# Weight loads of two units at a time with rows of 8 KB, and contiguous early loads, in a decoder layer on eight cores

## The chip, the cores and the metric

One Trainium2 chip, the same program on eight cores; each core computes the output rows of 64 of the 512 tokens. There is no exchange between cores: each reads the activations and all weights that it needs from memory itself. The metric is the device time of the slowest core in microseconds (us), the median of several runs.

## What is computed

A hybrid decoder layer in float32, on x of 512 tokens and 1024 channels. The reference, cut to what matters here:

```python
proj = x @ w_in                                       # w_in: 1024 x 4256
q_a, kv_a, k_r, qkv_d, gates = jnp.split(proj, SPLITS, axis=-1)
y_a = mla_attention(q_a, kv_a, k_r, g_q_a, w_uq, g_kv_a, w_ukv) @ w_o_mla
o_b = dilated_attention(qkv_d[:, :, 0], qkv_d[:, :, 1], qkv_d[:, :, 2])
y_b = o_b.reshape(B, S, DIL_WIDTH) @ w_o_dil
g = jax.nn.sigmoid(gates.reshape(B, S, N_BRANCH, D) + b_gate)
mixed = (g[:, :, 0] * y_a + g[:, :, 1] * y_b) @ w_out
h = layer_norm(ALPHA * x + mixed, ln1_g, ln1_b)
f = jnp.square(jax.nn.relu(h @ w_ff1)) @ w_ff2        # 1024 x 4096 and 4096 x 1024
return layer_norm(ALPHA * h + f, ln2_g, ln2_b)
```

Latent attention compresses q to 384 and k, v to 256 channels, and `w_uq`, `w_ukv` (the KV up-projection) expand them to 8 heads. The dilated attention works on 8 heads of 64. Weights and x together are about 64 MB.

## The kernel before

**Units.** The weights are cut into *units* of up to 128 rows (one per SBUF partition) by 1024 columns of float32, 512 KB each. By kind and use: eight `lora` (672 columns: q_a, kv_a, k_r), each with an `x` tile of 512 columns; four `dv` (values of the dilated attention, two row blocks of 512 columns each); eight `dqk` (its queries and keys); three `uq` (768 columns); two `ukv` (keys, values; two row blocks of 512 columns each); sixteen `z` (the gates); eight `o` (both output projections); eight `out`; 32 `ff1` and 32 `ff2`. `UNITS` lists them in order of use, `ORDER` the steps of all engines, in which `MIDDLE`, a list written by hand, interleaves z, ukv and o with attention. Each engine's program walks through `ORDER`.

**Loads.** SyncE (SP) issues every weight load, in the order of `UNITS` (line 404). An x or lora load takes rows straight from the tensor in memory; so do dv, dqk: a row of w_in's first part is 2208 columns long, and a load takes 672, 1024 or 512 columns of each of 128 rows. dv and ukv take two DMAs of 2 KB rows each. z, o, out, ff1 and ff2 are each one contiguous block with rows of 4 KB. A unit lands in one of 20 places of `raw_loads`, or of 24 *late* places, which lie on memory that the attention stage gives back: 4 after dqk ends (`late_raw_loads_of_x`), 12 after ukv.1 is used (`..._of_ring`), 4 and 4 after the two halves of attention (`..._of_values`, `..._of_keys`). The planner at the top (`SLOT`, `BEFORE`) gives every load a place and says what has to be finished before it: a split (below), a unit's last matmul, or the stage for a late place. SP waits in program order, so a load whose place is not free holds up all loads behind it, and the `ln` rows and constants that are issued among them. Each place has one semaphore, `raw_in`.

**Early units** (x, lora, dv, dqk, uq, ukv) are split into a rounded high part and a low rest: ACT copies (line 477), DVE subtracts (line 676), GpSimd copies the core's own columns of x (line 424). TensorE then takes three passes over the parts (lines 889, 894). The split parts lie in a ring of five places (`weight_parts`), and a raw place is free once its unit is split.

**Later units** (z, o, out, ff1, ff2) are read by TensorE as they are, by `rows_1024` (line 938): two matmuls of 512 columns, each of which shows as two records, so four a unit. `landed(u)` makes TensorE wait for the load. After the last ff2 unit follow the statistics of the second layer norm, the normalising and the stores of the output.

Of the kernel before, what the change touches and what calls it, by code (L numbers as in the profile page):

```python
# [25 lines left out]
P = 128  # L26
D, S, DFF = 1024, 512, 4096
# [3 lines left out]
KD, KF = D // P, DFF // P  # L31
# [18 lines left out]
FB = 1024  # L50
NFB = DFF // FB
# [38 lines left out]
UN = {u: n for n, u in enumerate(UNITS)}  # L90
UNIT_W = {"lora": C_DQ, "uq": HEADS * QK}

# [4 lines left out]
LAG = 1  # L97
NRAW, NLATE = 20, 24
LOADS, SPLITS = [], []
for _n, _u in enumerate(UNITS):  # L100
    if _n < KD:
        LOADS.append(("x", _n))
        SPLITS.append(("x", _n))
    LOADS.append(_u)
    if _u in RN:
        SPLITS.append(_u)
LN = {u: n for n, u in enumerate(LOADS)}
SN = {u: n for n, u in enumerate(SPLITS)}
# [10 lines left out]
BY_PLACE = sorted(range(KD), key=place_of)  # L119
# [45 lines left out]

AFTER_X, AFTER_RING, AFTER_VALUES, AFTER_LAST = range(0, 4), range(4, 16), range(16, 20), range(20, NLATE)
SLOT, BEFORE = list(range(NRAW)), [None] * NRAW
for _kind, _n in ORDER:
# [42 lines left out]
def positions(core):  # L211

    order = tokens_of(core)
    return np.concatenate([order, np.ones(P)])[None, :].astype(np.float32)


def layer_kernel(nc, a, out):
    st, early, late_keys = ExitStack(), ExitStack(), ExitStack()
    with st:
        def sb(name, shape, dt=F32, stack=st):  # L220
            return stack.enter_context(nc.sbuf_tensor(name, shape, dt))

# [18 lines left out]
        xt = sb("x_t", [P, KD, 2, S], F32R, early)  # L241
# [31 lines left out]
        rows = sb("rows", [P, 2, S])  # L273
# [24 lines left out]

        raw_in = [sem(f"raw_in{n}") for n in range(NRAW + NLATE)]
        cst_in, cols_in, pos_in, ln_in = sem("cst_in"), sem("cols_in"), sem("pos_in"), sem("ln_in")  # L300
# [22 lines left out]

        w_in = a["w_in"][0]

        def load(u):

            kind, n = u
            rows = slice(n * P, (n + 1) * P)
            if kind == "x":  # L330
                return [(0, a["x_t"][rows, :])]
            if kind == "lora":
                return [(0, w_in[rows, C_Q:C_DQ])]
            if kind == "dqk":
                return [(0, w_in[rows, C_DQ:C_DV])]
            if kind == "ukv":
                return [(k * DW, a["w_ukv"][0][k * P:(k + 1) * P, n * DW:(n + 1) * DW]) for k in range(NKVL)]
            if kind == "dv":
                return [(i * DW, w_in[(2 * n + i) * P:(2 * n + i + 1) * P, C_DV:C_GATE]) for i in range(2)]
            if kind == "z":  # L340
                return [(0, a["w_gate"][n])]
            if kind == "o":
                j = n % PAIRS
                return [(0, a[("w_o_dil", "w_o_mla")[n // PAIRS]][0][j * P:(j + 1) * P, :])]
            if kind == "ff1":
                return [(0, a["w_ff1"][n // KD * KD + BY_PLACE[n % KD]])]
            if kind == "out":
                k = BY_PLACE[n]
                return [(0, a["w_out"][0][k * P:(k + 1) * P, :])]
            name = {"uq": "w_uq", "ff2": "w_ff2"}[kind]  # L350
            return [(0, a[name][0][rows, :])]

# [3 lines left out]

        RAW_COUNT, _count = {}, [0] * (NRAW + NLATE)
        for n, u in enumerate(LOADS):
            _count[SLOT[n]] += 16 * len(load(u))
            RAW_COUNT[u] = _count[SLOT[n]]  # L360

        def raw_place(u):
            slot = SLOT[LN[u]]
            if slot < NRAW:
                return raw[:, slot, :]
            for places, buf in ((AFTER_X, late_x), (AFTER_RING, late_r), (AFTER_VALUES, late_v), (AFTER_LAST, late_k)):
                if slot - NRAW in places:
                    first = (slot - NRAW - places.start) * FB
                    return buf[:, first:first + FB]

        def parts(u):

            src = raw_place(u)
            if u[0] == "x":
                return src[:, 0:S], xt[:, u[1], 0, :], xt[:, u[1], 1, :]
# [10 lines left out]
        @block.sync  # L386
        def _(sp):
            for n, u in enumerate(LOADS):
                if BEFORE[n] in SN:
                    sp.wait_ge(w_low, SN[BEFORE[n]] + 1)  # L390
                    if BEFORE[n][0] == "x":
                        sp.wait_ge(xo_set, BEFORE[n][1] + 1)
                elif BEFORE[n] is not None:
                    sp.wait_ge(unit_done, UN[BEFORE[n]] + 1)
                elif SLOT[n] - NRAW in AFTER_X:
                    sp.wait_ge(unit_done, UN[("dqk", KD - 1)] + 1)
                elif SLOT[n] - NRAW in AFTER_RING:
                    sp.wait_ge(unit_done, UN[("ukv", 1)] + 1)
                elif SLOT[n] - NRAW in AFTER_VALUES:
                    sp.wait_ge(pv_ps, PAIRS)  # L400
                elif SLOT[n] - NRAW in AFTER_LAST:
                    sp.wait_ge(pv_ps, 2 * PAIRS)
                for first, src in load(u):
                    sp.dma_start(raw_place(u)[:, first:first + src.shape[1]], src).then_inc(raw_in[SLOT[n]], 16)  # L404
                if u == ("o", 2 * PAIRS - 1):
# [3 lines left out]
                if u == ("lora", KD - 1):  # L409
                    sp.dma_start(ident[:, :], a["ident"]).then_inc(cst_in, 16)  # L410
                    sp.dma_start(cst[:, :], a["const"]).then_inc(cst_in, 16)
            for c in range(2):
                cs = slice(c * S // 2, (c + 1) * S // 2)
                sp.wait_ge(rows_set, 3 + c)
                sp.dma_start(out[:, cs], rows[0:OWN, 1, cs]).then_inc(out_done, 16)
            sp.wait_ge(out_done, 64)

        @block.gpsimd
        def _(pool):
            def own_rows(k):  # L420
# [44 lines left out]
        def _(act):  # L465
# [410 lines left out]
        def _(pe):  # L876
# [6 lines left out]
            def landed(u):  # L883
                pe.wait_ge(raw_in[SLOT[LN[u]]], RAW_COUNT[u])

# [379 lines left out]
```

## Time and profile before

| | us |
|---|---|
| median of 3 runs | 213.72 |
| lowest, highest | 213.67, 229.95 |
| the profiled execution | 213.18 |
| its span, slowest core (core 6) | 211.4 |
| spans of the eight cores | 208.5 to 211.4 |
| busy in the span: PE, ACT, DVE, GpSimd | 195.5, 74.2, 69.1, 17.5 |

The profile is of one execution, taken on the slowest core unless a row says otherwise. Times count from the first instruction of the core. PE is TensorE, PEld its weight loads, SPq the queue of SyncE. In the windows each row gives the stretch and its length, then for PE, PEld, DVE, ACT and POOL the busy time and the number of instructions, then the granted clock of TensorE (as a share of full speed), the mean busy share of the core's 16 DMA engines, and GB/s. In a timeline a row gives start, duration, engine, line, operation, tiles and count; in brackets stands how long the engine was idle before it, and what ended that. "DMA to landing" is the time from issue until the whole load has arrived. The row of a queue gives packets, MB, and the share of 16 engines' span.

### The profile page before, as it was taken

To read this page: it belongs to the slowest core of one execution; us is meant where nothing else is said; L and a number is where in the kernel's file an instruction comes from. 1 tells how busy PE (TensorE), PEld (TensorE's weight loads), DVE (VectorE), ACT (ScalarE), POOL (GpSimd) and SP (SyncE) were. 2 spreads that over 40 slices of the span, in tenths; PEclk is the share of its full clock that TensorE was granted. 3 is DMA by queue.
4 is the path that set the end of the run, shared out by engine and by line. 5 is a ranking of instruction groups with operands and counts; after the bars stand their busy time and mean duration, and the time that the engine had idled before them with its cause. 6 is when DMAs were issued, how large, how long until landed. Compare 5 with 4: busy or idle time off the path is not lost.

```text
span 211.4 us, 2707 instructions; the slowest of 8 cores (208.5 to 211.4 us)
## 1 busy us (share of the span) xinstructions
PE 195.5 (92%) x1043; PEld 108.3 (51%) x1043; DVE 69.1 (33%) x136; ACT 74.2 (35%) x145; POOL 17.5 (8%) x29
## 2 busy tenths in 40 slices
PE   5899899999999998999999989979999999999760
PEld 1689788899997657433334445323333333332110
DVE  1599364946567024325324121223000000000013
ACT  4577289567471237423232571040121211000000
POOL 1122500000640041200000000000000000000000
PEclk9999999999999999999999999958999999999998
DMA  6999999999999999999999999999999999999601
GB/s 163 248 306 330 308 308 333 336 329 339 331 334 325 332 333 346 317 314 315 340 333 331 346 339 331 324 318 326 352 343 309 340 343 335 302 334 333 221 14 50
DMA packets 20222, 64.52 MB, mean 305 GB/s; under 512 B 2409, under 2 KB 2793, under 8 KB 20210
## 3 DMA queue, kind: packets, MB, share of 16 engines
q1 hardware_dynamic: 19904, 64.21, 92.8%
q10 hardware_dynamic: 306, 0.15, 0.3%
q8 instruction: 8, 0.13, 0.2%
q14 instruction: 4, 0.03, 0.1%
HBM read 64.09 MB, written 0.26 MB: 304 GB/s over the span
## 4 chain that ended last, share of the span: by engine, by line
PE 71%; DMA 14%; SPq 5%; ACT 4%; DVE 3%; issue 2%; DVEq 0%; ACTq 0%
PE bank L938 34%; PE bank L894 20%; DMA late_raw_loads_of_values<-in_w_ff 9%; DMA raw_loads<-in_w_in 5%; SPq L404 5%; PE bank L1082 3%; PE bank L889 3%; PE bank L1092 2%; PE bank L1106 1%; PE bank L1184 1%; PE bank L1148 1%; ACT kv_then_probabilities L561 1%; PE bank L1076 1%; ACT L561 1%; PE bank L1170 1%
## 5 line engine op out<-in xcount | busy, mean ns | idle before, releaser
L676 DVE TENSOR_TENSOR weight_parts<-raw_loads,weight_parts 128x1024 fp32r<-128x1024 f32 (+2 forms) x25 | 27.2, 1106 | 15.1 <-ACT weight_parts L477 14.9
L894 PE MATMUL bank<-weight_parts,x_t 128*128 128x288 f32 (+1 forms) x168 | 30.7, 336 | 0.9 <-DVE weight_parts L676 0.9
L894 PEld LDWEIGHTS bank<-weight_parts,x_t 128*128 128x128 f32 x168 | 27.1, 189 | 3.9 <-DVE weight_parts L676 1.1
L477 ACT ACTIVATE weight_parts<-raw_loads 128x1024 fp32r<-128x1024 f32 (+2 forms) x25 | 23.1, 940 | 11.8 <-DMA raw_loads<-in_w_in 8.5
L807 DVE BATCH_NORM_STATS2 bn_statistics<-bank 128x6 f32<-128x512 f32 x2 | 1.4, 700 | 66.4 <-PE bank L938 66.4
L894 PE MATMUL bank<-x_t,weight_parts 128*128 128x384 f32 x96 | 18.1, 336 | 0.0
L894 PEld LDWEIGHTS bank<-x_t,weight_parts 128*128 128x128 f32 x96 | 17.0, 188 | 0.7
L938 PE MATMUL bank<-raw_loads,hidden_t 128*64 128x512 f32 x60 | 14.8, 605 | 2.3 <-DMA raw_loads<-in_w_ff 2.3
L938 PE MATMUL bank<-raw_loads,x_own 128*64 128x512 f32 x64 | 16.1, 608 | 0.0
L938 PE MATMUL bank<-raw_loads,h_t 128*64 128x512 f32 x68 | 15.1, 594 | 0.0
L595 ACT ACTIVATE deviation<-deviation,eps 128x1 f32<-128x1 f32 x2 | 0.6, 294 | 39.2 <-DVE deviation L814 39.2
L889 PE MATMUL bank<-weight_parts,x_own_parts 128*128 128x384 f32 (+1 forms) x32 | 10.5, 411 | 1.1 <-DVE weight_parts L676 1.1
L938 PE MATMUL bank<-late_raw_loads_of_ring,hidden_t 128*64 128x512 f32 x48 | 10.5, 592 | 0.0
L938 PEld LDWEIGHTS bank<-raw_loads,hidden_t 128*64 128x64 f32 x60 | 3.6, 135 | 12.6 <-DMA raw_loads<-in_w_ff 8.3
L449 POOL TENSOR_SCALAR q_a_then_bias<-distance,attention_constants 128x384 f32<-128x384 f32 x4 | 5.7, 1421 | 50.7 <-PE bank L1015 30.0
L938 PEld LDWEIGHTS bank<-raw_loads,h_t 128*64 128x64 f32 x68 | 4.8, 137 | 9.3 <-issue 9.3
L938 PE MATMUL bank<-late_raw_loads_of_ring,h_t 128*64 128x512 f32 x28 | 8.8, 779 | 0.5 <-issue 0.5
L615 ACT ACTIVATE projection_halves<-bank 128x512 f32<-128x512 f32 x4 | 2.4, 597 | 17.5 <-PE bank L938 17.5
L619 ACT ACTIVATE hidden_t<-bank 128x512 f32<-128x512 f32 x4 | 2.4, 597 | 13.6 <-PE bank L1184 13.6
L938 PEld LDWEIGHTS bank<-raw_loads,x_own 128*64 128x64 f32 x64 | 3.6, 135 | 7.0 <-issue 7.0
L938 PEld LDWEIGHTS bank<-late_raw_loads_of_ring,hidden_t 128*64 128x64 f32 x48 | 3.4, 137 | 6.9 <-issue 6.9
L889 PEld LDWEIGHTS bank<-weight_parts,x_own_parts 128*128 128x128 f32 x32 | 5.6, 197 | 2.5 <-DVE weight_parts L676 2.0
(176 smaller groups left out, 239.0 us busy)
## 6 DMA issues: line engine op xcount, KB each, us to landing
raw_loads<-in_w_ff SPq DMA_DIRECT2D x32, 512.0 KB, 19.2
late_raw_loads_of_ring<-in_w_ff SPq DMA_DIRECT2D x19, 512.0 KB, 18.9
raw_loads<-in_w_gate SPq DMA_DIRECT2D x16, 512.0 KB, 18.2
raw_loads<-in_w_in SPq DMA_DIRECT2D x8, 512.0 KB, 15.6
raw_loads<-in_w_in SPq DMA_DIRECT2D x8, 336.0 KB, 9.5
late_raw_loads_of_ring<-in_w_out SPq DMA_DIRECT2D x5, 512.0 KB, 10.6
late_raw_loads_of_values<-in_w_ff SPq DMA_DIRECT2D x5, 512.0 KB, 18.7
raw_loads<-in_x_t SPq DMA_DIRECT2D x8, 256.0 KB, 9.0
```

The costliest lines, as they stand in the source:

```text
L404: sp.dma_start(raw_place(u)[:, first:first + src.shape[1]], src).then_inc(raw_in[SLOT[n]], 16)
L449: nc.gpsimd.tensor_scalar(bias[:, j % 2, :], distance[:, 0:DKEYS], const("slope")[:, j:j + 1], None, ALU.mult).then_inc(pchain, 1)
L477: ins = nc.scalar.activation(high, src, copy)
L561: nc.scalar.activation(prob[:, n, 0:w], src, ACT.Exp, bias=nm[:, n:n + 1], scale=factor, accum_out=rs[:, n:n + 1]).then_inc(exp_set, 1)
L615: nc.scalar.activation(zraw[:, b % 2, 0:S], bank[6 + b % 2][:, :], ACT.Relu).then_inc(f_read, 1)
L619: nc.scalar.activation(ff[:, b * FT:(b + 1) * FT, :].rearrange("p k n -> p (k n)"), bank[5 - b % 2][:, :], ACT.Square).then_inc(f_set, 1)
L676: nc.vector.tensor_tensor(dst, src, high.bitcast(F32), ALU.subtract).then_inc(signal, 1)
L889: ins = nc.tensor.matmul(out_, stationary, ring[:, slot, s, columns], start=first and s == 0, stop=last and s == 1)
L894: ins = nc.tensor.matmul(out_, stationary(s), moving(m), start=first and n == 0, stop=last and n == 2)
L938: ins = nc.tensor.matmul(acc[c * OWN:(c + 1) * OWN, :], stationary, raw_place(u)[:, c * S:(c + 1) * S], start=first, stop=last, skip_group ...
L1082: ins = nc.tensor.matmul(b[head, 0:w], q[head, j, :], k[head, j, :], start=g < PAIRS, stop=True)
L1092: ins = nc.tensor.transpose(bank[2 + g % 2][:, t * P:(t + 1) * P], prob[:, g % 2, t * P:(t + 1) * P], ident[:, :])
```

## The change

The loads are grouped, and the host lays the weights out in the order of the groups.

- A place now holds 2048 columns (`PAIR`), and there are 10 of them and 12 late ones: the same memory in double pieces (late: 2, 6, 2, 2). `GROUPS` gives each place its load or loads. ukv, z, o, out, ff1 and the first 30 ff2 units come as **one transfer of two units** with rows of 8 KB; the last two ff2 units stay single, in places of their own.
- x with lora, dv, dqk and uq share a place two by two but keep a transfer each, with a semaphore each (`raw_in[slot][i]`).
- The host packs all transfers of a width into one tensor (`xw512`, `xw672`, `w768`, `w1024`, `w2048`), each transfer a contiguous block in order of use. dv and ukv thereby become one DMA where they were two, and no load steps over part of a row any more.
- A place is given back once all units of its group are split or used (`_used`); the load behind waits for the last of them.
- In SP's order ukv now stands ahead of z.0 to z.2.

```diff
-NRAW, NLATE = 20, 24
-LOADS, SPLITS = [], []
+NRAW, NLATE = 10, 12
+PAIR = 2 * FB
...
+GROUPS = [[[("x", k)], [("lora", k)]] for k in range(KD)]
+for _kind, _lo, _hi in (("dv", 0, KD // 2), ("dqk", 0, KD - 2), ("uq", 0, NQL), ("dqk", KD - 2, KD), ("ukv", 0, 2), ("z", 0, 2 * KD),
+                        ("o", 0, 2 * PAIRS), ("out", 0, KD), ("ff1", 0, NFB * KD), ("ff2", 0, KF - 2)):
+    for _n in range(_lo, _hi, 2):
+        _pair = [(_kind, _k) for _k in range(_n, min(_n + 2, _hi))]
+        GROUPS.append([[_u] for _u in _pair] if _kind in ("dv", "dqk", "uq") else [_pair])
+GROUPS += [[[("ff2", _k)]] for _k in range(KF - 2, KF)]
...
-AFTER_X, AFTER_RING, AFTER_VALUES, AFTER_LAST = range(0, 4), range(4, 16), range(16, 20), range(20, NLATE)
+AFTER_X, AFTER_RING, AFTER_VALUES, AFTER_LAST = range(0, 2), range(2, 8), range(8, 10), range(10, NLATE)
...
     if _left is not None:
-        SLOT.append(SLOT[LN[_left]])
-        BEFORE.append(_left)
+        _group = GN[_left]
+        _used[_group] += 1
+        if _used[_group] == sum(len(_transfer) for _transfer in GROUPS[_group]):
+            SLOT.append(SLOT[_group])
+            BEFORE.append(_left)
...
-                for first, src in load(u):
-                    sp.dma_start(raw_place(u)[:, first:first + src.shape[1]], src).then_inc(raw_in[SLOT[n]], 16)
+                for i, (first, width, src) in enumerate(sources(group)):
+                    sp.dma_start(pair_place(SLOT[n])[:, first:first + width], src[:, 0:width]).then_inc(raw_in[SLOT[n]][i], 16)
...
             def landed(u):
-                pe.wait_ge(raw_in[SLOT[LN[u]]], RAW_COUNT[u])
+                pe.wait_ge(*landing(u))
...
+                    row = np.zeros((P, PITCH if width == PAIR else width), np.float32)
+                    row[:, 0:width] = np.concatenate([rows_of(u, x_t) for u in transfer], axis=1)
+                    found.setdefault(name, []).append(row)
```

How SP's program moves at the three places that matter. First the early part, before (a dv or ukv unit is two loads of 128x512):

```order
L404 DMA raw_loads<-in_w_in 128x512 x8
L404 DMA raw_loads<-in_w_in 128x1024 x6
L404 DMA raw_loads<-in_w_uq 128x768 x3
L404 DMA raw_loads<-in_w_in 128x1024 x2
L404 DMA raw_loads<-in_w_gate 128x1024 x3
L404 DMA raw_loads<-in_w_ukv 128x512 x4
L404 DMA raw_loads<-in_w_gate 128x1024 x13
L404 DMA raw_loads<-in_w_o_dil 128x1024 x4
```

And with the change, where the eleven pairs are ukv, eight of z and two of o:

```order
L414 DMA raw_loads<-in_w1024 128x1024 x10
L414 DMA raw_loads<-in_w768 128x768 x3
L414 DMA raw_loads<-in_w1024 128x1024 x2
L414 DMA raw_loads<-in_w2048 128x2048 x11
```

The eight dv loads of 512 columns are four of 1024, in one row with dqk; ukv went ahead of z, and from it on every load is a pair.

The second place is SP around its wait for ukv.1, which stands ahead of the first load into `late_raw_loads_of_ring`. Before:

```order
L408 DMA ln_rows_and_halves<-in_ln 2x640 x4
L404 DMA raw_loads<-in_w_out 128x1024 x3
L404 DMA late_raw_loads_of_ring<-in_w_out 128x1024 x5
L404 DMA late_raw_loads_of_ring<-in_w_ff1 128x1024 x7
L404 DMA raw_loads<-in_w_ff1 128x1024 x12
```

With the change:

```order
L418 DMA ln_rows_and_halves<-in_ln 2x640 x4
L414 DMA raw_loads<-in_w2048 128x2048
L414 DMA late_raw_loads_of_ring<-in_w2048 128x2048 x6
L414 DMA raw_loads<-in_w2048 128x2048 x6
```

Ahead of the wait stood three w_out units; now there are two (one pair), and the third comes behind it. The third place is the end of SP's loads, before:

```order
L404 DMA raw_loads<-in_w_ff2 128x1024 x12
L404 DMA late_raw_loads_of_values<-in_w_ff2 128x1024
L415 DMA out_y<-rows 64x256 x2
```

With the change:

```order
L414 DMA raw_loads<-in_w2048 128x2048 x6
L414 DMA late_raw_loads_of_values<-in_w1024 128x1024 x2
L425 DMA out_y<-rows 64x256 x2
```

Six pairs stand for the twelve units, and the last two units are single loads into two places.

## Rows read from the trace of the kernel before

**Rows 1.** The medians of the two dies.

```profile
die 0 (median of its cores): 210.0 us, clock 0.988
die 1 (median of its cores): 210.0 us, clock 0.989
```

**Rows 2.** The page's slices of the span, core 6: PE in busy tenths, GB/s moved.

```profile
PE   5899899999999998999999989979999999999760
...
GB/s 163 248 306 330 308 308 333 336 329 339 331 334 325 332 333 346 317 314 315 340 333 331 346 339 331 324 318 326 352 343 309 340 343 335 302 334 333 221 14 50
```

**Rows 3.** The chain that ended last, core 6: start us, us, what.

```profile
12.38 11.25 DMA raw_loads<-in_w_in
...
67.15 2.73 PE bank L938 x12
...
185.46 18.05 DMA late_raw_loads_of_values<-in_w_ff
```

**Rows 4.** PE in order of time, core 6, ff2: start us, us, what.

```profile
176.15 2.79 PE L938 MATMUL bank<-raw_loads,hidden_t 128*64 128x512 f32 x12
178.77 10.47 PE L938 MATMUL bank<-late_raw_loads_of_ring,hidden_t 128*64 128x512 f32 x48
189.07 5.53 PE L938 MATMUL bank<-raw_loads,hidden_t 128*64 128x512 f32 x24
195.12 1.08 PE L938 MATMUL bank<-raw_loads,hidden_t 128*64 128x512 f32 x4 [0.52 <-DMA raw_loads<-in_w_ff]
...
203.56 1.08 PE L938 MATMUL bank<-late_raw_loads_of_values,hidden_t 128*64 128x512 f32 x4
```

**Rows 5.** Busy time by stretch, core 6: last two columns DMA share, GB/s.

```profile
25.00:35.00 10.00, 9.14 (x41) 7.43 (x40) 5.34 (x6) 7.66 (x18) 0.00 (x0) 1.00 0.99 316
87.00:88.00 1.00, 1.00 (x5) 0.19 (x4) 0.00 (x0) 0.55 (x1) 0.00 (x0) 1.00 0.84 274
88.00:89.00 1.00, 1.00 (x7) 0.36 (x6) 0.00 (x0) 0.49 (x1) 0.00 (x0) 1.00 0.77 262
92.00:185.00 93.00, 90.86 (x519) 34.99 (x517) 16.45 (x42) 22.88 (x53) 0.00 (x0) 0.96 1.00 329
...
198.00:200.00 2.00, 1.30 (x6) 0.40 (x8) 0.00 (x0) 0.00 (x0) 0.00 (x0) 1.00 0.37 150
200.00:201.00 1.00, 0.85 (x4) 0.00 (x0) 0.00 (x0) 0.00 (x0) 0.00 (x0) 1.00 0.14 57
...
202.00:203.60 1.60, 1.29 (x8) 0.24 (x6) 0.00 (x0) 0.00 (x0) 0.00 (x0) 1.00 0.04 18
```

**Rows 6.** The page's DMA queues: SP's queue.

```profile
q1 hardware_dynamic: 19904, 64.21, 92.8%
```

**Rows 7.** The same microsecond on core 0 (first) and core 1: DMA share, GB/s.

```profile
90.00:91.00 1.00, 1.00 (x8) 0.20 (x4) 0.00 (x0) 0.00 (x0) 0.00 (x0) 1.00 0.85 299
...
90.00:91.00 1.00, 1.00 (x6) 0.33 (x6) 0.97 (x2) 0.00 (x0) 0.00 (x0) 1.00 1.01 414
```

**Rows 8.** PE's waits in the first 26 us, in order of time, core 6.

```profile
10.45 0.62 PE L889 MATMUL bank<-weight_parts,x_own_parts 128*128 128x384 f32 x2 [0.67 <-DVE weight_parts L676]
...
13.08 0.62 PE L889 MATMUL bank<-weight_parts,x_own_parts 128*128 128x384 f32 x2 [0.43 <-DVE weight_parts L676]
...
26.02 16.66 PE L894 MATMUL bank<-weight_parts,x_t 128*128 128x512 f32 x72 [0.86 <-DVE weight_parts L676]
```

**Rows 9.** SP: longest wait; issue after ukv.1; landing of load 1, of that, from 160 us.

```profile
SPq L404 <- PE bank L894: 12.8, 2, 10.7
...
86.94 2.56 SPq L404 DMA_DIRECT2D late_raw_loads_of_ring<-in_w_out  x5
...
DMA to landing us min/median/max: 2.9/2.9/2.9
...
DMA to landing us min/median/max: 8.5/8.5/8.5
...
DMA to landing us min/median/max: 18.8/19.7/20.6
```

More of the change, by code:

```diff
@@ L90 @@
 UN = {u: n for n, u in enumerate(UNITS)}
[L91 removed]
+UNIT_W = {"x": S, "lora": C_DQ, "uq": HEADS * QK}
 RINGED = ("lora", "dv", "dqk", "uq", "ukv")
@@ L297, in layer_kernel @@
         mx, nm, rs, rr = (stat[:, 16 + 2 * n:18 + 2 * n] for n in range(4))
-        raw_in = [sem(f"raw_in{n}") for n in range(NRAW + NLATE)]
+        raw_in = [[sem(f"raw_in{n}_{i}") for i in range(2)] for n in range(NRAW + NLATE)]
         cst_in, cols_in, pos_in, ln_in = sem("cst_in"), sem("cols_in"), sem("pos_in"), sem("ln_in")
@@ L322, in layer_kernel, with sources, pair_place @@
         dchain, pchain = sem("vector_chain"), sem("pool_chain")
[L324 to L351, printed above, removed]
+        TAKEN = {}
+        def sources(group):
+            found = []
+            for transfer in group:
+                name, width = table_of(transfer)
+                n = TAKEN[name] = TAKEN.get(name, -1) + 1
+                found.append((OFFSET[transfer[0]], width, a[name][n]))
+            return found
         def own_tile(buf, tile):
             return buf[:, place_of(tile) * OWN:(place_of(tile) + 1) * OWN]
[L357 to L363, printed above, removed]
+        RAW_COUNT, _count = {}, [[0, 0] for _ in range(NRAW + NLATE)]
+        for n, group in enumerate(GROUPS):
+            for i, transfer in enumerate(group):
+                _count[SLOT[n]][i] += 16
+                for u in transfer:
+                    RAW_COUNT[u] = _count[SLOT[n]][i]
+        def pair_place(slot):
             if slot < NRAW:
@@ L367, in raw_place, with landing @@
                 if slot - NRAW in places:
-                    first = (slot - NRAW - places.start) * FB
-                    return buf[:, first:first + FB]
+                    first = (slot - NRAW - places.start) * PAIR
+                    return buf[:, first:first + PAIR]
+        def raw_place(u):
+            return pair_place(SLOT[GN[u]])[:, OFFSET[u]:OFFSET[u] + UNIT_W.get(u[0], FB)]
+        def landing(u):
+            return raw_in[SLOT[GN[u]]][TRANSFER[u]], RAW_COUNT[u]
         def parts(u):
@@ L387, in _ @@
         def _(sp):
-            for n, u in enumerate(LOADS):
+            for n, group in enumerate(GROUPS):
                 if BEFORE[n] in SN:
                     sp.wait_ge(w_low, SN[BEFORE[n]] + 1)
-                    if BEFORE[n][0] == "x":
+                    if BEFORE[n][0] == "lora":
                         sp.wait_ge(xo_set, BEFORE[n][1] + 1)
@@ L1222, in _, with table_of @@
                     h_rows(n)
-WEIGHTS = ["w_o_mla", "w_o_dil", "w_out", "w_ff2"]
+def table_of(transfer):
+    width = sum(UNIT_W.get(u[0], FB) for u in transfer)
+    return ("xw" if transfer[0][0] in ("x", "lora") else "w") + str(width), width
 def kernel(**inputs):
@@ new lines @@
+    w_uq = np.asarray(inputs["w_uq"])[0].reshape(NQL, P, HEADS, QK)
+    w_uq = np.concatenate([w_uq[..., :NOPE].reshape(NQL, P, HEADS * NOPE), w_uq[..., NOPE:].reshape(NQL, P, HEADS * ROPE)], axis=2)
+    gate = w_in[:, C_GATE:].reshape(KD, P, 2, D).transpose(2, 0, 1, 3).reshape(2 * KD, P, D)
+    w_ff1 = np.asarray(inputs["w_ff1"])[0].reshape(KD, P, NFB, FB)
+    w_o = np.concatenate([np.asarray(inputs[name])[0] for name in ("w_o_dil", "w_o_mla")]).reshape(2 * PAIRS, P, D)
+    w_out, w_ff2 = np.asarray(inputs["w_out"])[0].reshape(KD, P, D), np.asarray(inputs["w_ff2"])[0].reshape(KF, P, D)
@@ new lines, in rows_of @@
+    def rows_of(u, x_t):
+        kind, n = u
+        rows = slice(n * P, (n + 1) * P)
+        if kind == "x":
+            return x_t[rows]
+        if kind == "lora":
+            return w_in[rows, C_Q:C_DQ]
+        if kind == "dv":
+            return np.concatenate([w_in[k * P:(k + 1) * P, C_DV:C_GATE] for k in (2 * n, 2 * n + 1)], axis=1)
+        if kind == "dqk":
+            return w_in[rows, C_DQ:C_DV]
+        if kind == "out":
+            return w_out[BY_PLACE[n]]
+        if kind == "ff1":
+            return w_ff1[BY_PLACE[n % KD], :, n // KD]
+        return {"uq": w_uq, "ukv": w_ukv, "z": gate, "o": w_o, "ff2": w_ff2}[kind][n]
@@ new lines, in tables @@
+    def tables(kinds, x_t=None):
+        found = {}
+        for group in GROUPS:
+            for transfer in group:
+                if (transfer[0][0] in ("x", "lora")) == kinds:
+                    name, width = table_of(transfer)
+                    row = np.zeros((P, PITCH if width == PAIR else width), np.float32)
+                    row[:, 0:width] = np.concatenate([rows_of(u, x_t) for u in transfer], axis=1)
+                    found.setdefault(name, []).append(row)
+        return {name: np.stack(rows) for name, rows in found.items()}
@@ L1245 @@
+    shared.update(tables(False))
     by_place = [np.asarray(inputs[name]).reshape(KD, P)[BY_PLACE] for name in ("ln1_g", "ln1_b")]
@@ L1254 @@
         order = tokens_of(core)
-        own = dict(shared, x_t=np.ascontiguousarray(x[order].T), const=constants(core), pos=positions(core),
+        own = dict(shared, **tables(True, np.ascontiguousarray(x[order].T)), const=constants(core), pos=positions(core),
                    cols=np.ascontiguousarray(np.concatenate(columns + [np.tile(order[:OWN], 2)[None, :]]).T.astype(np.float32)))
```

47 lines of the change are left out of this document (24 added, 23 removed).

## The prediction

> **What bounds the kernel now.** I read the cores first: both dies have the same median, 210.0 us, and nearly the same clock, so the slowest core, core 6 (211.4 us), can stand for all [rows 1]. The slices of the span come next: TensorE (PE) is busy nine tenths or more almost throughout, and the DMA engines move 302 to 352 GB/s from the fourth slice to the fourth from the end [rows 2]. Two resources are full at once, so the share of busy time settles nothing; the chain of waits does. It is an arrival in only two places: an early w_in load that lands 11.25 us after its issue, and the last load of all, issued at 185.46 and landed 18.05 us later, at 203.5 [rows 3]. Between them it is a row of matmuls.
>
> The end is therefore a race between two lines, and I need the distance. *TensorE's line:* twelve ff2 units (x48, four records each) run back to back from 178.77 to 189.07, which is 10.30 / 12 = 0.86 us a unit. ff2 unit 4 starts at 176.15, so with all weights there the 28 units left would end at 176.15 + 28 x 0.86 = 200.2. The last one really ends at 203.56 + 1.08 = 204.6 [rows 4]. TensorE thus has 4.4 us of slack against the loads, and no speed of loading can give more than that at the end. *The loads' line:* from 92 to 185 us the DMA share is 1.00 at 329 GB/s; at the end it falls to 0.37, then 0.14, and 0.04 over the last 1.6 us [rows 5]. One engine of sixteen is a share of 0.06, so at the very end only about one DMA engine still works, and that lagging engine sets the last landing.
>
> **The change part by part.** It turns 96 units (ukv 2, z 16, o 8, out 8, ff1 32, ff2 30) into pairs. That is 96 x 524,288 B = 50.3 MB of the 64.2 MB which SP's queue moves [rows 6], now in rows of 8 KB where they had 4 KB (ukv 2 KB). The bytes are the same, and the instructions of PE, ACT, DVE and GpSimd keep their order.
>
> *Price of a row.* The trace has no load with 8 KB rows, so its rate has to be bounded. Two stretches give a line. From 25 to 35 us, where the w_in loads with 2 KB rows (dv) land, the rate is 316 GB/s; from 92 to 185, with 4 KB rows only, it is 329 [rows 5]. A row then occupies one of sixteen engines for 2048 x 16 / 316 = 103.7 ns, or 4096 x 16 / 329 = 199.2 ns. If a row costs a fixed part and a part by bytes, the fixed part is 2 x 103.7 - 199.2 = 8.2 ns, and one of 8 KB takes 2 x 199.2 - 8.2 = 390.2 ns: 336 GB/s, 2.1% more. For the pairs this is 50.3 MB / 329 = 152.9 us against 149.7, a gain of 3.2 us. The lower bound of the gain is nothing, if the memory and not the engine sets 329 (rival 1). The upper bound comes from one of core 1's best microseconds, 414 GB/s [rows 7]; that would save over 30 us and runs into TensorE at once, so the upper bound is the slack itself. I take 3.2, since it comes from the two stretches nearest in kind.
>
> The Trainium skill (DMA: Bandwidth & Descriptors, "Why small descriptors are slow (HBM only)") speaks against this much: it puts the overhead of a packet at about 3 cycles beside one cycle for each 32 B. As an estimate from that page, 4 KB costs 128 + 3 and 8 KB 256 + 3 cycles, 1.1% less for the same bytes, and the gain on the pairs would be 1.7 us instead of 3.2. No row here shows those cycles.
>
> *Early loads.* dv becomes four loads with 4 KB rows for eight with 2 KB: 2.1 MB at 316 against 329 is 6.6 against 6.4 us, -0.3. lora, dqk and uq keep the width of their rows and only become contiguous. I cost that at 0; the bound is what TensorE waits early on, 0.67 + 0.43 + 0.86 = 2.0 us [rows 8], and +0.5 if another placement in memory is less lucky. In SP's order ukv moves ahead of z, whose first use is only at 67.15 [rows 3]: nothing.
>
> *Slots.* A pair frees its slot when both units are used, so SP gets a place later by one unit. The normal cover is large: a load lands about 19 us after its issue [rows 9]. It is thin at one place. After the third w_out unit SP waits for ukv.1, until 86.94 (its longest wait, 10.7 us, on L894), and the DMA share falls to 0.84 and 0.77 just after [rows 5, 9]. With the change two w_out units instead of three are issued ahead of this wait (the second place shown in the change). One unit less is 0.52 MB / 329 = 1.6 us less cover, so the mean engine will stand idle longer. But the lagging engine has work left: the first load after the wait lands only after 8.5 us [rows 9], far more than a load into empty queues needs (2.9 us for the first one, [rows 9]), so it had some 5 us queued. Less 1.6 for the unit and about 1 for the faster rows, 2 to 3 us remain. I cost the hole at 0, bounds 0 and +1.6. Behind SP's wait stand all later loads, so this is the wait that could eat the gain.
>
> *Wait for a pair.* TensorE now waits for both units of a pair where it runs at the pace of arrivals, only in the last seven units (from 195.12, 0.52 us waited, on) [rows 4]. Units 30 and 31 stay single, so behind the last landing stand the same 1.1 us of matmuls. The pair 28, 29 needs 2 x 0.86 = 1.7 us, the two single units arrive over 2 x 1.6 us; it is done in time: 0.
>
> *Sum.* -3.2 - 0.3 = -3.5 us for the loads' line, 203.5 to 200.0. That is TensorE's own line (200.2), and where two lines meet some waits stay: +0.5. So -3.0 us. The profiled execution took 213.18 (span 211.4 and 1.8 around it), which gives 210.2; the median of the runs is 213.72, 0.5 above, and on that base it is 210.7. I forecast 210.7. A difference under about 2% (4.3 us) is what a measurement of this kernel can't tell from none.
>
> **The rivals.**
> 1. *The rows bring nothing: the memory shared by two cores is the bound.* For it: where core 1 rises to 414, core 0 is at 299, together 713, so one core may take what the other leaves [rows 7]. Against it: the usual sum is 2 x 329 = 658, well below, and the fit of 2 to 4 KB found a cost per row. Then only -0.3 remains: 213.4. The Trainium skill (HBM Reference, specifications) names about 716 GB/s for the pair of cores. The trace agrees in that sum; by that rule 8 KB rows could still gain up to 358 / 329, 9%, before the memory stops them.
> 2. *The rows bring more, and TensorE is the bound.* If fewer and longer reads also cut the stalls on the memory, the loads' line passes TensorE's. 4.4 us at the end, and about 1 of the 2.0 us early, end at 213.7 - 5.4 = 208.3. For it: 713 stands 8% above the usual 658. Against: the DMA share is 1.00 with 4 KB rows already, and the fit gives 2%. The Trainium skill (Perfetto Trace Analysis, on larger DMA sizes) holds that going from 2 KB to 4 or 8 KB can improve throughput dramatically; from 2 to 4 KB this trace shows 316 to 329, which is 4%.
> 3. *Slower: the hole behind ukv.1.* If longer rows give nothing and the lagging engine runs dry after all, the unit less in the queue costs its full 1.6 us: 213.7 + 1.6 = 215.3. It decides once the backlog of the lagging engine at SP's issue is below the 1.6 us taken away. For it: the dip to 0.77. Against: the 8.5 us.
> 4. *The rows are not what they say:* if the DMA hardware cuts 8 KB rows into 4 KB pieces, rows cost what they did, the queue's packets stay near 19,900, and the result is rival 1's, 213.4. It shares rival 1's chance.
>
> **How the numbers follow.** The forecast (209.3 to 212.3) gets 0.46, rivals 1 and 4 together 0.21, rival 2 0.22, rival 3 0.11. Faster by over 2% means below 209.4: all of rival 2 and a little of the forecast's edge, 0.26. Slower by over 2% means above 218; it needs more than rival 3's price, perhaps a bad placement in memory or stalls that grow with the row, 0.06. Within 2%: 0.68. The range reaches down to nearly rival 2's best (208.0) and up past rival 1 (213.9), leaving out most of rival 3 and a deeper early gain.
>
> **What the profile after would show.** Right: on SP's queue 19,904 packets less 94 x 64 for the pairs, 384 for ukv and 512 for dv, so some 13,000 [rows 6]; about 336 GB/s in the long middle stretch at a share of 1.00; the last landing near 200.5; at most a few tenths of a microsecond of waits ahead of the last ff2 units. A dip after ukv.1 deeper than 0.77, with the first landing behind it still at 5 us or more, would bear out the costing of the hole. Wrong: the same 329 GB/s with fewer packets (rival 1); packets unchanged (rival 4); ff2 ending with no wait at all while the DMA stands idle ahead of it (rival 2); a first landing of 3 us after ukv.1 and a later end (rival 3). A new wait of TensorE for loads between 67 and 176 us would fell the argument on slots.

## The result and the profile after

| | before | with the change |
|---|---|---|
| median, us | 213.69 | 210.89 |
| lowest | 212.72 | 210.13 |
| profiled execution; span of its slowest core | 213.18; 211.4 | 211.18; 209.4 |

The ratio to the kernel before is 0.9892, 95% interval 0.9853 to 0.9931: 2.3 us by the ratio (1.5 to 3.1), 2.8 us by the medians, clear of no change and short of 2%. Some executions on this chip are several per cent longer for every kernel; ratios here leave them out, so in some runs below the median says less than the ratio.

First the page of the kernel after, now of core 0, which ended last [against rows 2 and 6]:

```profile
span 209.4 us, 2653 instructions; the slowest of 8 cores (205.5 to 209.4 us)
...
PE   5889999999999999999999998979999999997570
...
DMA  5999999999999999579999999999999999999911
GB/s 149 245 332 297 348 342 335 273 336 343 343 335 357 330 344 334 203 224 297 316 322 358 311 372 330 343 360 338 347 352 340 358 343 354 335 310 302 344 73 50
...
q1 hardware_dynamic: 12128, 64.20, 91.5%
```

The packets of SP's queue fell from 19,904 to 12,128 at the same bytes, so 8 KB rows are real packets of 8 KB. The prediction had counted down to some 13,000; the 864 that it missed are 54 x 16, as each of the 54 loads that are gone also had 16 small packets (e7, with three loads more than the change, has 12,560: 3 x (128 + 16) more). Most slices now lie above 330 GB/s. But the seventeenth and eighteenth, at 203 and 224, show the other half of the story. The windows of core 0 take it apart (last two columns DMA share and GB/s):

```profile
24.00:34.00 10.00, 9.68 (x52) 8.26 (x51) 5.56 (x6) 8.69 (x19) 1.18 (x4) 1.00 1.00 345
84.00:94.00 10.00, 10.00 (x60) 5.45 (x62) 4.29 (x10) 2.97 (x7) 2.27 (x2) 1.00 0.62 209
...
86.00:87.00 1.00, 1.00 (x6) 0.83 (x5) 0.96 (x3) 0.73 (x3) 0.95 (x1) 1.00 0.54 229
87.00:88.00 1.00, 1.00 (x6) 0.57 (x6) 0.16 (x1) 0.24 (x2) 0.00 (x0) 1.00 0.29 123
88.00:89.00 1.00, 1.00 (x6) 0.19 (x4) 0.00 (x0) 0.51 (x1) 0.00 (x0) 1.00 0.04 16
89.00:90.00 1.00, 1.00 (x7) 0.32 (x6) 0.00 (x0) 0.49 (x1) 0.00 (x0) 1.00 0.00 0
90.00:91.00 1.00, 1.00 (x6) 0.20 (x4) 0.00 (x0) 0.00 (x0) 0.00 (x0) 1.00 0.56 164
...
100.00:180.00 80.00, 77.86 (x451) 30.54 (x451) 14.09 (x37) 20.46 (x46) 0.00 (x0) 1.00 0.99 343
...
198.00:200.00 2.00, 0.99 (x6) 0.42 (x8) 0.00 (x0) 0.00 (x0) 0.00 (x0) 1.00 0.90 367
200.00:201.00 1.00, 1.00 (x8) 0.35 (x6) 0.00 (x0) 0.00 (x0) 0.00 (x0) 1.00 0.09 37
```

The same three long windows of the kernel before, on core 6:

```profile
24.00:34.00 10.00, 9.14 (x44) 7.51 (x43) 5.36 (x5) 7.38 (x18) 0.58 (x2) 1.00 0.98 314
84.00:94.00 10.00, 10.00 (x57) 4.63 (x58) 3.34 (x9) 2.72 (x7) 1.88 (x2) 1.00 0.97 318
100.00:180.00 80.00, 77.86 (x437) 29.96 (x435) 13.89 (x36) 19.77 (x44) 0.00 (x0) 0.96 1.00 334
```

Three things are to be seen. The rate rose, to 343 here; the mean of the eight cores' rows from 100 to 180 us is 332.4 before and 342.1 after. The share falls through 0.54 and 0.29 to 0.04 and 0.00: every one of the sixteen engines runs dry. And at the end it drops from 0.90 to 0.09 at once, where on core 6 it had dribbled away over some five microseconds before [rows 5].

SP in order of time, core 0, and below it the time to landing of the load issued at 87.91 and of those issued from 160 to 165 us:

```profile
70.55 0.36 SPq L414 DMA_DIRECT2D raw_loads<-in_w  x1
87.91 4.77 SPq L414 DMA_DIRECT2D late_raw_loads_of_ring<-in_w  x6
...
DMA to landing us min/median/max: 6.8/6.8/6.8
...
DMA to landing us min/median/max: 34.4/34.8/35.5
```

SP has issued its one pair of w_out by 70.9 and then waits for ukv.1 until 87.91. The queues are nearly empty by 88, and it takes until after 90 for bytes to flow again. The long wait is SP's alone: TensorE has no wait for a load between 67 and 176 us on this core, as before. TensorE's end, core 0 [against rows 4]:

```profile
176.04 10.47 PE L948 MATMUL bank<-late_raw_loads_of_ring,hidden_t 128*64 128x512 f32 x48
186.34 5.32 PE L948 MATMUL bank<-raw_loads,hidden_t 128*64 128x512 f32 x24
192.74 1.94 PE L948 MATMUL bank<-raw_loads,hidden_t 128*64 128x512 f32 x8 [1.08 <-DMA raw_loads<-in_w]
195.93 1.94 PE L948 MATMUL bank<-raw_loads,hidden_t 128*64 128x512 f32 x8 [1.26 <-DMA raw_loads<-in_w]
199.01 1.94 PE L948 MATMUL bank<-raw_loads,hidden_t 128*64 128x512 f32 x8 [1.14 <-DMA raw_loads<-in_w]
200.77 1.89 PE L948 MATMUL bank<-late_raw_loads_of_values,hidden_t 128*64 128x512 f32 x8
```

The pace is 0.86 us a unit as before (10.30 for twelve), and the waits come ahead of pairs (x8 is two units): 1.08, 1.26 and 1.14, together 3.5 us, where the prediction allowed a few tenths of a microsecond. The loads' line is still the bound on this core.

### The profile page after: what moved, and what is told of

It reads as the page before. It is cut to its first block, busy times and chain, and to the rows that moved or that the text cites. A ratio compares the mean times of both kernels' runs of the same rounds, so it can differ in the third digit from the quotient of the medians.

```text
span 209.4 us, 2653 instructions; the slowest of 8 cores (205.5 to 209.4 us)
## 1 busy us (share of the span) xinstructions
PE 193.0 (92%) x1043; PEld 109.2 (52%) x1043; DVE 69.0 (33%) x136; ACT 74.3 (36%) x145; POOL 17.1 (8%) x29
## 3 DMA queue, kind: packets, MB, share of 16 engines
q1 hardware_dynamic: 12128, 64.20, 91.5%
## 4 chain that ended last, share of the span: by engine, by line
PE 62%; DMA 23%; SPq 5%; ACT 4%; DVE 3%; issue 2%; DVEq 0%; ACTq 0%
PE bank L948 26%; DMA raw_loads<-in_w 23%; PE bank L904 20%; SPq L414 4%; PE bank L1092 3%; PE bank L899 3%; PE bank L1102 2%; PE bank L1116 1%; PE bank L1158 1%; ACT kv_then_probabilities L571 1%; PE bank L1086 1%; ACT L571 1%; DVE weight_parts L686 1%; PE bank L1137 1%; PE bank L1194 1%
## 5 line engine op out<-in xcount | busy, mean ns | idle before, releaser
L904 PE MATMUL bank<-weight_parts,x_t 128*128 128x288 f32 (+1 forms) x168 | 31.9, 346 | 0.3 <-DVE weight_parts L686 0.3
L904 PEld LDWEIGHTS bank<-weight_parts,x_t 128*128 128x128 f32 x168 | 28.3, 198 | 3.3 <-DVE weight_parts L686 0.5
L948 PE MATMUL bank<-raw_loads,hidden_t 128*64 128x512 f32 x56 | 13.1, 599 | 3.5 <-DMA raw_loads<-in_w 3.5
L948 PE MATMUL bank<-raw_loads,h_t 128*64 128x512 f32 x72 | 16.0, 593 | 0.0
L948 PEld LDWEIGHTS bank<-raw_loads,hidden_t 128*64 128x64 f32 x56 | 3.7, 136 | 11.9 <-issue 7.4
L787 DVE RECIPROCAL row_statistics<-row_statistics 128x1 f32<-128x1 f32 x8 | 1.3, 162 | 15.9 <-ACT kv_then_probabilities L571 15.9
```

Of the source, the lines that this page charges most:

```text
L904: ins = nc.tensor.matmul(out_, stationary(s), moving(m), start=first and n == 0, stop=last and n == 2)
L948: ins = nc.tensor.matmul(acc[c * OWN:(c + 1) * OWN, :], stationary, raw_place(u)[:, c * S:(c + 1) * S], start=first, stop=last, skip_group ...
```

## The experiments

Two questions were left: what makes the rate, and whether the hole after ukv.1 costs anything at the end. Edits are to the changed kernel unless said otherwise; ratios are to the kernel before on the same chip. The chip of e1 to e4 granted TensorE less (see the last section): there the kernel before took 217.3 us, on the others 213.7 to 214.7. Absolute times are therefore compared within a chip only, and ratios across chips with care.

**e1, single loads of 4 KB rows.**

```diff
-        GROUPS.append([[_u] for _u in _pair] if _kind in ("dv", "dqk", "uq") else [_pair])
+        GROUPS.append([[_u] for _u in _pair])
```

> The changed kernel with its pairs of places and contiguous blocks, but every unit its own load with rows of 4 KB and its own semaphore. Theory A (the length of a row sets the rate: 8 KB rows give 338 GB/s from 92 to 180 us, 4 KB rows gave 331): the rate falls to 330-332 GB/s. The hole after ukv.1 stays, as two w_out units still stand ahead of SP's wait, a little shallower (1.5 to 2.5 us of DMA time lost). The last landing comes 2 us later, about 213 us, no better than the kernel before. Rival B (contiguous blocks and one tensor for all give the rate, not the row): 337-339 GB/s stays, 210.5 to 211 us.

Ratio 1.0005 (0.9981 to 1.0029), 217.45 us.

**e2, one load for two units, but rows of 4 KB in memory.**

```diff
+                    if width == PAIR:
+                        dst, src = dst.rearrange("p (u n) -> p u n", u=2), src.rearrange("(u p) n -> p u n", u=2)
...
-                    row[:, 0:width] = np.concatenate([rows_of(u, x_t) for u in transfer], axis=1)
+                    row = np.concatenate([rows_of(u, x_t) for u in transfer], axis=0 if width == PAIR else 1)
```

> One load of 1 MB for two units, as in the change, but each partition's 8 KB come from two rows of 4 KB in memory (two contiguous blocks of 512 KB, one after the other). Theory A: the rate is that of 4 KB rows, 330-332 GB/s, about 213 us, equal to e1. Rival C (half as many DMAs and completions give the rate): 337-339 GB/s and 210.5 to 211 us. About 19,000 packets on SP's queue either way if a row in memory makes a packet.

Ratio 1.005 (1.0021 to 1.0079), 218.42 us. The windows of the two (e1 on core 4, then e2 on core 6), and after them e2's queue:

```profile
84.00:94.00 10.00, 9.44 (x57) 6.64 (x56) 3.76 (x8) 7.00 (x14) 2.25 (x2) 1.00 0.33 103
100.00:180.00 80.00, 77.86 (x448) 30.53 (x448) 16.46 (x42) 21.57 (x51) 0.00 (x0) 0.96 1.00 332
```

```profile
84.00:94.00 10.00, 9.45 (x52) 6.28 (x49) 3.77 (x8) 6.92 (x14) 2.26 (x2) 1.00 0.29 99
100.00:180.00 80.00, 77.87 (x434) 30.06 (x432) 16.46 (x42) 20.71 (x50) 0.00 (x0) 0.92 0.99 331
...
q1 hardware_dynamic: 18272, 64.20, 90.3%
```

Over eight cores both give 332.6 GB/s, the rate of the kernel before (332.4), though both have the contiguous blocks of the change in one tensor, and e2 has the change's number of loads. Rivals B and C fall: in the long stretch it is the length of a row in memory that sets the rate, not contiguity and not the number of loads. The chip is not the cause either, as e3 and e4 below, with 8 KB rows on the same chip, have 337.8 and 339.2. Why e2 took 1.0 us more than e1 at the same rate stays open.

**e3, z.3 ahead of ukv.1.**

```diff
-    exp.0 q_t.0 latent.4 max.1 scale.0 latent.5 exp.1 q_t.1 latent.6 scale.1
+    exp.0 q_t.0 latent.4 max.1 scale.0 latent.5 exp.1 z.3 q_t.1 latent.6 scale.1
     latent.7 ukv.1
-    z.3 p_t.0 z.4 p_copy.0 scores.2 z.5 z.6 max.2 pv.0 p_t.1 z.7 z_end.0 pv_out.0 p_copy.1 exp.2 scores.3 z.8 scale.2
+    p_t.0 z.4 p_copy.0 scores.2 z.5 z.6 max.2 pv.0 p_t.1 z.7 z_end.0 pv_out.0 p_copy.1 exp.2 scores.3 z.8 scale.2
```

> z.3 moves ahead of q_t.1 in the list written by hand, so that the pair z.2, z.3 gives its place back before ukv.1 is done and two pairs of w_out are issued ahead of SP's wait instead of one (four units; the kernel before had three). ukv.1 ends 0 to 0.9 us later. Theory A (the hole in which all 16 DMA engines run dry costs the last landing what it lasts, some 2.5 to 3 us, and hides most of what the faster rows give): the DMA share from 86 to 90 us stays above 0.8 and the last load lands 1.5 to 3 us earlier, up to TensorE's own line, 208 to 209.5 us. Rival D (the hole is free, since the lagging engine kept working and the end is TensorE's): the hole closes and the time stays at 210.5 to 211; the DMA share at the end then dribbles out over 4 to 5 us again as in the kernel before, because nothing lets the lagging engine catch up.

**e4, no w_out queued at all.**

```diff
+                elif n == GN[("out", 0)]:
+                    sp.wait_ge(unit_done, UN[("ukv", 1)] + 1)
```

> The first pair of w_out is put behind SP's wait for ukv.1 too, so that no w_out unit is queued there: two units less of cover (3.2 us at 338 GB/s). Theory A: the hole grows by 3 us and the last landing and the end come about 3 us later, 213.5 to 214. Rival D (the hole is free): within 0.7 us of 210.9.

e3: ratio 0.9892 (0.9858 to 0.9926), 215.19 us. e4: 1.0053 (1.0027 to 1.0079), 218.88 us. Their slowest cores (e3 on core 6, then e4 on core 1):

```profile
84.00:94.00 10.00, 10.00 (x61) 6.95 (x60) 3.75 (x8) 7.02 (x14) 2.25 (x2) 1.00 0.44 160
100.00:180.00 80.00, 77.86 (x440) 30.19 (x439) 16.46 (x42) 21.39 (x50) 0.00 (x0) 0.94 1.00 335
```

```profile
84.00:94.00 10.00, 9.44 (x57) 6.67 (x55) 3.75 (x8) 6.93 (x13) 2.25 (x2) 1.00 0.01 3
100.00:180.00 80.00, 77.85 (x448) 30.38 (x446) 16.46 (x42) 22.06 (x52) 0.00 (x0) 0.97 1.00 338
```

The two have the same rows and nearly the same rates from 100 us on (337.8 and 339.2 GB/s over eight cores) and differ by four w_out units in the queue, which make 3.7 us. The expected share above 0.8 did not come in e3: ukv.1 ended later on this chip, and even four units ran out (the mean share from 84 to 94 is 0.60, against 0.10 in e4). Rival D falls all the same. e1 lies 2.3 us above e3, with slower rows and two units less.

**e5, the change again.**

> The changed kernel once more, unchanged, so that the chip of the runs before (TensorE clock 0.93 instead of 0.99) or of these can be told from the edit. If this chip grants TensorE about 0.93: the hole after ukv.1 starts at the same time and ends later, since ukv.1 ends later, 4 us or more of DMA time lost; ratio to the kernel before 0.985 to 0.995. If it grants 0.99: 0.989 as in the first measurement. Theory A puts it 1% to 1.5% ahead of e1 and e2 (by ratio to the kernel before, which e1 had 1.0005 and e2 1.005); rivals B and C put it level with them.

Ratio 0.9895 (0.9848 to 0.9942): the first result, repeated on a chip with TensorE's clock near 0.99. Only this ratio is used.

**e6, early loads with the old pitch.** lora, dqk and dv again come from w_in, dv as two loads:

```diff
+                if kind == "lora":
+                    found.append([(at, width, a["w_in"][rows, C_Q:C_DQ])])
+                elif kind == "dqk":
+                    found.append([(at, width, a["w_in"][rows, C_DQ:C_DV])])
+                elif kind == "dv":
+                    found.append([(at + i * DW, DW, a["w_in"][(2 * k + i) * P:(2 * k + i + 1) * P, C_DV:C_GATE]) for i in range(2)])
```

> The changed kernel with lora, dv and dqk taken from w_in as before: rows with a pitch of 8832 bytes, dv as two loads of 2 KB rows; pairs with 8 KB rows stay. Theory A (the rows of the early loads give their own part): from 25 to 35 us 315-320 GB/s instead of 338-342, TensorE's first dv matmul 0.5 to 1 us later, ukv.1 later by as much, and the end 0.3 to 1 us later than e5. Rival E (early loads don't matter, since they only make the hole after ukv.1 start earlier): the same time as e5 within 0.3 us, and a hole that is shorter by about 0.7 us.

Ratio 0.9916 (0.9872 to 0.996), so 0.4 us above e5 by the middle values and not resolved. Its rows (core 1):

```profile
24.00:34.00 10.00, 9.12 (x46) 7.70 (x46) 4.69 (x4) 5.25 (x7) 1.62 (x4) 1.00 1.02 306
...
84.00:94.00 10.00, 10.00 (x60) 5.35 (x62) 4.19 (x10) 2.89 (x7) 2.27 (x2) 1.00 0.75 253
```

Over eight cores the early rate is 312.1 where the change has 341.5 and the kernel before 316.6, so the layout does set the early rate. Whether it reaches the end is not decided between theory A and rival E. The mean share from 84 to 94 is 0.84, against 0.77 in the first profile of the change; but e7, with contiguous early loads on the same chip as e6, has 0.85, so a hole that shrinks with slower early loads is not shown.

**e7, single loads for the last eight ff2 units; e8, e3 and e7 together.**

```diff
-        GROUPS.append([[_u] for _u in _pair] if _kind in ("dv", "dqk", "uq") else [_pair])
+        GROUPS.append([[_u] for _u in _pair] if _kind in ("dv", "dqk", "uq") or (_kind, _n >= KF - 8) == ("ff2", True) else [_pair])
```

> The last eight ff2 units come as single loads with 4 KB rows instead of the last two only (pairs of places stay). Theory A (in the race at the end a pair makes TensorE wait for its second unit: waits of 1.1 to 1.3 us ahead of three pairs on the slowest core, but the last two single units already decide the end): 0 to 0.5 us faster than e5, waits split into smaller ones with the same sum to the end. Rival F (waiting for a pair costs its full second unit, over 1 us): 1 us faster or more than e5.

> e3 (z.3 ahead of q_t.1) and e7 (last eight ff2 units single) together. Theory A (the hole costs the last landing its length; the pairs' waits cost little): faster than e5 by 1 to 2.5 us, level with e3 by ratio (0.989 there) or 0.1% to 0.3% better, and better than e7 by 1 us or more. Rival D (the hole is free): level with e7.

e7: 0.9892 (0.9835 to 0.9948), level with e5, so the gain of 1 us or more that rival F needs is not seen; the interval is 1.2 us wide to each side. e8: 0.9813 (0.978 to 0.9846), 2.2 us below e7 by the medians (210.24 against 212.41) on the same chip. The two differ in z.3 alone, and in the hole: the share from 84 to 94 is 0.85 in e7 and 0.99 in e8 over eight cores. The rows of the slowest cores (e7 on core 0, then e8 on core 4):

```profile
84.00:94.00 10.00, 10.00 (x58) 4.41 (x56) 3.08 (x8) 3.02 (x7) 1.58 (x2) 1.00 0.79 245
```

```profile
84.00:94.00 10.00, 10.00 (x60) 5.10 (x59) 3.52 (x9) 3.21 (x9) 2.05 (x2) 1.00 0.99 340
```

**e9, e3 with e1's edit; e10, the kernel before with e3's edit; e11 and e12, e3 again.**

> z.3 ahead of q_t.1 as in e3, with every unit its own load of 4 KB rows as in e1: four w_out units ahead of SP's wait, no hole, but the rate of 4 KB rows. Theory A (hole and rate are two separate terms that add up): 332-333 GB/s from 100 to 180 us, a DMA share above 0.8 from 84 to 94, and a time 1.5 to 3 us above e11 (8 KB rows, same list), 0 to 1 us below the kernel before. Rival G (closing the hole alone gives all that e8 gained; longer rows only make the hole): within 0.5 us of e11.

> The kernel before with only z.3 moved ahead of q_t.1: four w_out units ahead of SP's wait instead of three. Theory A: the dip to 0.77-0.84 at 87-89 us goes, worth about 0.4 us of mean DMA time, and the rate stays 332; 0 to 0.7 us below the kernel before. Rival G: it gains 2 us or more without any of the change.

> e3 again, on the chip of these runs: the changed kernel with only z.3 moved (pairs to the end but the last two units). Theory A: 339-341 GB/s from 100 to 180 us, share above 0.9 from 84 to 94, ratio to the kernel before 0.980 to 0.985 if TensorE's clock is near 0.99 and 0.987 to 0.991 if it is near 0.93. If it lies at e8's ratio (0.981), the hole alone and not the single loads at the end made e8.

> e11 once more, in five rounds, since its ratio (0.9745) rests on two undisturbed runs and lies below e8's (0.9813) with the same list and fewer single loads. Theory A: TensorE's own line is the bound with the hole closed (no wait for a load in ff2 on the slowest core, or one of at most 1.3 us), so the ratio is e8's within 0.3%, 0.978 to 0.984 at a clock near 0.99. Rival H (single 4 KB loads at the end cost e8 0.7%): 0.972 to 0.977.

| kernel | hole | rows of the pairs | ratio (95%) |
|---|---|---|---|
| e1, on its slower chip | open | 4 KB, contiguous | 1.0005 (0.9981 to 1.0029) |
| e10 | closed | 4 KB, layout of before | 0.9990 (0.9962 to 1.0019) |
| e9 | closed | 4 KB, contiguous | 0.9879 (0.9841 to 0.9918) |
| the change; e5 | open | 8 KB | 0.9892 (0.9853 to 0.9931); 0.9895 |
| e8 | closed | 8 KB, but 4 KB in the last eight ff2 units | 0.9813 (0.9780 to 0.9846) |
| e12 | closed | 8 KB | 0.9806 (0.9778 to 0.9835) |
| e11 | closed | 8 KB | 0.9745 (0.9687 to 0.9803) |

e11's profile (core 6, slowest) shows the hole gone and the long stretch at 339; below it is the end of ff2, which on this core holds no wait for a load any more:

```profile
84.00:94.00 10.00, 10.00 (x59) 4.96 (x60) 3.20 (x8) 3.55 (x10) 1.71 (x2) 1.00 1.00 341
100.00:180.00 80.00, 77.86 (x439) 30.11 (x437) 13.33 (x34) 19.75 (x44) 0.00 (x0) 0.96 1.00 339
...
178.66 10.47 PE L948 MATMUL bank<-late_raw_loads_of_ring,hidden_t 128*64 128x512 f32 x48
188.96 8.75 PE L948 MATMUL bank<-raw_loads,hidden_t 128*64 128x512 f32 x40
197.54 1.89 PE L948 MATMUL bank<-late_raw_loads_of_values,hidden_t 128*64 128x512 f32 x8
```

e12 does not repeat this in full. On its slowest core, core 0, the hole is gone too, but three waits for pairs are left, 2.9 us in all; its expectation allowed one, of at most 1.3 us:

```profile
84.00:94.00 10.00, 10.00 (x59) 4.88 (x59) 3.13 (x8) 3.62 (x10) 1.64 (x2) 1.00 1.00 342
...
192.10 1.94 PE L948 MATMUL bank<-raw_loads,hidden_t 128*64 128x512 f32 x8 [0.74 <-DMA raw_loads<-in_w]
195.34 1.94 PE L948 MATMUL bank<-raw_loads,hidden_t 128*64 128x512 f32 x8 [1.31 <-DMA raw_loads<-in_w]
198.16 1.94 PE L948 MATMUL bank<-raw_loads,hidden_t 128*64 128x512 f32 x8 [0.88 <-DMA raw_loads<-in_w]
```

e9 against that, on core 3, its slowest:

```profile
84.00:94.00 10.00, 10.00 (x62) 5.46 (x62) 4.16 (x10) 2.74 (x7) 2.25 (x2) 1.00 0.97 311
100.00:180.00 80.00, 77.86 (x451) 30.38 (x450) 13.96 (x36) 19.77 (x44) 0.00 (x0) 1.00 1.00 331
...
PE bank L948 <- DMA raw_loads<-in_w: 4.2, 9, 0.9
```

With the hole closed, 4 KB rows leave 4.2 us of waits for loads on the slowest core, 8 KB rows 2.9 (e12) or none (e11). In time the longer rows are worth 0.7% by e12 against e9, and 1.3% by e11, which ran on e9's chip. Rival G falls on both sides: z.3 alone gives the kernel before nothing (e10), since it hardly had a hole (mean share 0.985), and closing it under the change gives 0.9%. e11's ratio rests on two executions; e12, with five, agrees with e8, so rival H falls and e12's ratio is the one to keep. At 0.9806 it is the fastest version here, ahead of both kernels: 210.09 us beside 214.03.

What e9 has over e10, 1.1%, is larger than I had thought: same row length in the pairs, same rate from 100 to 180 (331.8 and 330.5). They differ in the early loads (341.1 against 313.6 GB/s from 24 to 34 us), in 335.4 against 332.6 from 40 to 80, in ukv's place and in the pairs of places. These were not separated in a kernel without a hole.

## Why the prediction came out as it did

- *The race of two lines.* Borne out, but not to its end. With the hole closed, e11's slowest core ends ff2 with no wait for a load, so TensorE's line is the bound there; in e12 the slowest core still waits 2.9 us, so on that core it is the loads' line.
- *The price of a row.* The size of the rate came out; the fit that gave it did not mean what it said. I had 329 to 336 GB/s, 2.1%. Over eight cores it is 332.4 to 342.1, 2.9%, and over all profiles 330.5 to 332.6 with 4 KB rows and 337.8 to 342.1 with 8 KB, 2.2% in the means. But the stretch from 25 to 35 us is not one of 2 KB rows. On core 6 it moved 3.16 MB in 1035 packets, 114 of them under 512 B; the rest average 3.4 KB, so about four fifths of the bytes came in 4 KB rows, those of dqk with their pitch. From 28 to 34 us, where they average 4 KB, the kernel before runs at 320.6 GB/s and e6 at 318.2 (eight cores); contiguous blocks, also in rows of 4 KB, give 337 to 344 there (the change, e1, e7, e9, e12). What made 316 differ from 329 was mostly the layout, so that 2.1% came near is luck. The estimate from the Trainium skill's figure for packets (DMA: Bandwidth & Descriptors, "Why small descriptors are slow (HBM only)"), 1.1%, was too small: the traces show 2.2%.
- *Early loads.* This term was mis-sized. I priced dv at -0.3 us and contiguity of lora and dqk at 0. The rate from 24 to 34 us went from 316.6 to 341.5 GB/s (335.4 in e7, 335.8 in e12), which for these ten microseconds alone is 0.5 to 0.7 us of DMA time. e9 lies 1.1%, 2.4 us, below e10, but the early loads are only one of the things that differ there.
- *The hole after ukv.1: the step that failed.* "I cost the hole at 0", because the lagging engine was thought to have 2 to 3 us left. It had nothing left: the share fell to 0.00. I had found the place, the 1.6 us of the missing unit and the 1 us of the faster rows, but not the 0.5 to 0.7 of the early loads, and I counted about 5 us of backlog by taking the program's first load (2.9 us) for what a load into empty queues needs. In e1 the queues had run dry too, and its first load of 512 KB behind the wait lands after 3.3 to 5.0 us, 4.0 in the mean of the cores; in the kernel before it took 6.0 to 8.5, mean 7.3. So the backlog was about 3.3 us, an estimate from these rows, and 3.3 - 1.6 - 1 - 0.7 leaves nothing. The sign that I had named for this costing, a first landing at 5 us or more, did appear (4.7 to 6.9 us) and could not tell: it is what a 1 MB load needs from dry queues (5.0 to 7.6 us in e2). DMA time lost from 84 to 94, over eight cores: (339 - 256) / 339 x 10 = 2.4 us (1.8 in e7), where it had been about 0.1. Closing it gave 0.9% (e12 against the change), 1.8 us, and 2.2 us in e8 against e7.
- *Waiting for a pair.* 0, as costed, within what e7 can resolve, though the rows show waits of over a microsecond.
- *The sum.* -3.0 us against -2.3 measured by the ratio, -2.8 by the medians. That it came close is luck, as three of its terms were off and their errors met. Read as steps between kernels: moving z.3 alone, -0.1% (e10); early loads, ukv's place and its rows, and places in pairs, -1.1% (e9 against e10), 2.4 us where I had 0.3; 8 KB rows, -0.7% (e12 against e9), 1.6 us where I had 3.2, or 2.9 us by e11; and the hole opened, +0.9%, 1.8 us where I had 0. The rate rose as forecast, but the time did not follow in full. Rival 3 had the mechanism of the hole but needed rows that bring nothing; rival 2, TensorE as the bound, is what e11 shows and e12 shows only in part.
- *The shorter dribble at the end* was not foreseen. From the last half microsecond with a share of 0.9 or more to the last bytes of weights it takes, in the mean of eight cores, 4.1 us in the kernel before and 3.9 in e10; 1.8 to 3.1 in the kernels with an open hole, e6 with its old early layout among them (2.0); and 2.4 to 4.2 in those with contiguous blocks and a closed hole. The old early layout alone does not make the engines lag. Whether a hole lets the lagging engine catch up, and so pays back a part of its cost, stays open.

## What to carry to other kernels

Here, with loads as the bound, longer rows in memory paid even above 4 KB, and contiguous blocks paid at the same length of row, but only as far as the issuing queue always had work. A rate that is to stand for one kind of load needs a stretch that holds only that kind; bytes per packet tell. Before grouping loads, look for the one wait that the issuing engine stands in longest, count the bytes queued ahead of it, and count again with the coarser units and the faster rate. A place in a hand-written order (here one z unit) was worth as much as the rows. A sum that comes out right is no proof of its terms: the window around the one thin place told more than the total.

## What the runs showed of the hardware that was not expected

- With 8 KB rows a load issued in the full queue lands after 34.8 us, with 4 KB rows after 19.7 [rows 9]. At 343 and 329 GB/s that is 11.9 and 6.5 MB in flight, an estimate, or about 1450 and 1600 rows. e2's loads of 1 MB in 4 KB rows land after 21.8 to 25.3 us in the same stretch (core 6), 7.8 MB at 331 GB/s: it is the longer row that nearly doubles the bytes in flight, not the larger load.
- Restarting empty queues costs time of its own. On core 0 SP issues at 87.91, nothing moves from 89 to 90, and from 90 to 91 it is half the rate; core 3 has the same 2 us. On core 1, on cores 2 and 4 in e1 and on core 6 in e4, bytes flow again about 1 us after the issue.
- On the chip of e1 to e4 the granted TensorE clock was 0.88 to 0.92 of full speed from 36 to 84 us, by core and run, in a stretch with TensorE busy all the time; on the others it was 1.00. ukv.1 ended there at 90 to 94 instead of 87 us, and the hole grew with it. The row of e1 (core 4) for this:

```profile
36.00:84.00 48.00, 48.00 (x231) 39.18 (x230) 23.27 (x41) 19.41 (x30) 8.02 (x6) 0.88 1.00 331
```
